# The dense stage's splits moved into the merge, the first query product moved ahead of its stage, and routing's weight splits moved off GpSimd

### What is the reference?

```python
def reference(x, mem, ...):
    mix = hybrid_mixer(x, ...)                  # three branches; sum of gates * (y_branch @ w_proj_branch), then @ w_out
    x = layer_norm(DN_ALPHA * x + mix, ln_mix_g, ln_mix_b)
    xa = memory_cross_attention(x, mem, w_q, w_k, w_v, w_o)
    x = layer_norm(DN_ALPHA * x + xa, ln_xa_g, ln_xa_b)
    ff = moe_ffn(x, router_w, router_b, w_gate, w_up, w_down)
    return layer_norm(DN_ALPHA * x + ff, ln_moe_g, ln_moe_b)

def memory_cross_attention(x, mem, w_q, w_k, w_v, w_o):      # 4 heads over 256 memory tokens
    q, k, v = x @ w_q, mem @ w_k, mem @ w_v
    p = softmax(q k^T * XA_DH ** -0.5)
    return (p @ v) @ w_o

def moe_ffn(x, w_router, b_router, w_gate, w_up, w_down):    # 16 experts, blocks of 128 rows
    expert, gate = group_limited_route(x, w_router, b_router)   # sigmoid, best of 4 groups, top 2 of its 4 experts
    # each expert's rows: silu(rows @ w_gate[e]) * (rows @ w_up[e]) @ w_down[e], weighted and summed per token
```

### What does the change do?

Four things are done, each visible in the diff. In the merge's third branch ScalarE and VectorE also split the first half of the dense weights and seven of the eight merged tiles, and the dense block splits only what is left. In the dense blocks the transposes of token groups 0 and 1 stand before the last two products. The first query product of cross attention, with its split, is issued at the end of the mixer's dense block (a high tile of its own, `xa_hi`), and the split of the second is made there too. In routing the first expert's gate weights are split by ScalarE ahead of its exponential and by VectorE between its small instructions, the up weights' remainder is made in the experts' block, the gate product is issued in the routing block, and GpSimd gathers the second expert's rows there instead of splitting.

```diff
--- before.py
+++ after.py
@@ -1503,6 +1503,8 @@
+        out_v_hi, out_v_lo, out_m_hi, out_m_lo = [psem("out_" + n_) for n_ in ("w_hi", "w_lo", "m_hi", "m_lo")]
         with ExitStack() as c2:
@@ -1513,6 +1515,14 @@
             MT = KT // 2
+            out_whi, out_mhi = ylo[:, 1], ylo[:, 2]
+            def turns_of(eng, at, turns, body):
+                if at < 2:
+                    in_turns(eng, turns, body)
+                else:
+                    for i in range(turns):
+                        body(i, i < turns - 1)
@@ -1581,8 +1591,18 @@
                                     y_hi(at + 1, next_y(at, j, i))
-                        in_turns(act, turns, body)
+                                if at == 2:
+                                    if j % 2 == 0:
+                                        k = 2 * i + j // 2
+                                        if k == 0:
+                                            act.wait_ge(wide_in[0], 16)
+                                        nc.scalar.activation(out_whi[:, k, :], wide[0][0][:, k, :], ACT.Copy).then_inc(out_v_hi, 1)
+                                    m = {2: 2 * i, 3: 2 * i + 1}.get(j, KT)
+                                    if m < KT - 1:
+                                        act.wait_ge(q_["m_done"], KT + m + 1)
+                                        nc.scalar.activation(out_mhi[:, m, :], mT[:, m, :], ACT.Copy).then_inc(out_m_hi, 1)
+                        turns_of(act, at, turns, body)
@@ -1598,6 +1618,11 @@
                             for j in range(4):
+                                if at == 2:
+                                    m = {3: 2 * i, 1: 2 * i - 1}.get(j, -1)
+                                    if m >= 0:
+                                        dve.wait_ge(out_m_hi, m + 1)
+                                        nc.vector.tensor_tensor(mlo[:, m, :], mT[:, m, :], out_mhi[:, m, :].bitcast(f32), ALU.subtract).then_inc(out_m_lo, 1)
                                 if at == 0:
@@ -1616,8 +1641,12 @@
                                     y_lo(at + 1, next_y(at, j, i))
-                        in_turns(dve, turns, body)
+                                if at == 2 and j % 2 == 0:
+                                    k = 2 * i + j // 2
+                                    dve.wait_ge(out_v_hi, k + 1)
+                                    nc.vector.tensor_tensor(wide[0][1][:, k, :], wide[0][0][:, k, :], out_whi[:, k, :].bitcast(f32), ALU.subtract).then_inc(out_v_lo, 1)
+                        turns_of(dve, at, turns, body)
@@ -1634,10 +1663,13 @@
                 rs_in, rs_out, x_done, t_psum, t_hi, t_done = [sem(f"{tag}_{n_}") for n_ in ("rs_in", "rs_out", "x_done", "t_psum", "t_hi", "t_done")]
-                m_hi, m_lo = sem(tag + "_m_hi"), sem(tag + "_m_lo")
+                m_hi, m_lo = (out_m_hi, out_m_lo) if split_x else (sem(tag + "_m_hi"), sem(tag + "_m_lo"))
                 v_hi, v_lo = [[sem(f"{tag}_w_{n_}{h}") for h in range(2)] for n_ in ("hi", "lo")]
-                mhi = ylo[:, 0]
-                whi = [ylo[:, 1], ylo[:, 2]]
+                if split_x:
+                    v_hi[0], v_lo[0] = out_v_hi, out_v_lo
+                have_m, have_w = (KT - 1, KT) if split_x else (0, 0)
+                mhi = ylo[:, 2]
+                whi = [ylo[:, 1], ylo[:, 0]]
                 with nc.Block() as block:
@@ -1668,36 +1700,36 @@
-                        for u in range(2 * NT - 1):
+                        for u in range(2 * NT - 2):
                             product(u)
                         turned(0)
+                        product(2 * NT - 2)
+                        turned(1)
                         product(2 * NT - 1)
-                        turned(1)
                         turned(2)
-                        if after_pe:
-                            after_pe(pe, t_done, turned)
-                        else:
-                            turned(3)
+                        after_pe(pe, t_done, turned)
...
                             for k in range(KT):
-                                if h == 0:
+                                if h == 0 and k >= have_m:
                                     nc.scalar.activation(mhi[:, k, :], mT[:, k, :], ACT.Copy).then_inc(m_hi, 1)
-                                nc.scalar.activation(whi[h][:, k, :], wide[h][0][:, k, :], ACT.Copy).then_inc(v_hi[h], 1)
+                                if h or k >= have_w:
+                                    nc.scalar.activation(whi[h][:, k, :], wide[h][0][:, k, :], ACT.Copy).then_inc(v_hi[h], 1)
                         if split_x:
...
                             nc.scalar.activation(xres[:, n, :], xres[:, n, :], ACT.Copy, scale=ALPHA).then_inc(ax, 1)
+                        if split_x:
+                            xa_g.split_hi(act, 0, 0, xa_hi)
                         for u in range(2 * NT):
...
                             nc.scalar.activation(dst[:, 4 * a:4 * a + 4, n * P:(n + 1) * P], v3(psum[(4 + u) % 8][:, :]), ACT.Copy).then_inc(t_hi if split_x else t_done, 1)
-                        if after_act:
-                            after_act(act)
+                        after_act(act)
@@ -1711,11 +1743,12 @@
                             for k in range(KT):
-                                if h == 0:
+                                if h == 0 and k >= have_m:
                                     dve.wait_ge(m_hi, k + 1)
                                     nc.vector.tensor_tensor(mlo[:, k, :], mT[:, k, :], mhi[:, k, :].bitcast(f32), ALU.subtract).then_inc(m_lo, 1)
-                                dve.wait_ge(v_hi[h], k + 1)
-                                nc.vector.tensor_tensor(wide[h][1][:, k, :], wide[h][0][:, k, :], whi[h][:, k, :].bitcast(f32), ALU.subtract).then_inc(v_lo[h], 1)
+                                if h or k >= have_w:
+                                    dve.wait_ge(v_hi[h], k + 1)
+                                    nc.vector.tensor_tensor(wide[h][1][:, k, :], wide[h][0][:, k, :], whi[h][:, k, :].bitcast(f32), ALU.subtract).then_inc(v_lo[h], 1)
@@ -1749,15 +1782,17 @@
                             dve.wait_ge(ax, n + 1)
+                            if n == NT - 1 and split_x:
+                                xa_g.split_lo(dve, nc.vector, 0, 0, xa_hi)
                             z_half(n, 0)
...
                                 x_lo(0)
+                                x_lo(1)
                             z_half(n, 1)
                             norm(n)
-                        for n in range(1, NT):
+                        for n in range(2, NT):
                             x_lo(n)
-                        if after_dve:
-                            after_dve(dve)
+                        after_dve(dve)
@@ -1781,7 +1816,23 @@
-        dense_and_norm("mix", 0, 0.5, True, load_mem)
+        xa_hi = [mid.enter_context(nc.sbuf_tensor("xa_hi", [P, KT, P], f32r))[:, :, :]]
+        xa_hi += [ylo[:, 1, 2 * b:2 * b + 2, :].rearrange("p k s -> p (k s)").rearrange("p (k c) -> p k c", k=KT) for b in (1, 0, 1)]
+        hi_v = ylo[:, 0, 0:4, :].rearrange("p a s -> p (a s)").rearrange("p (a k c) -> p a k c", a=2, k=KT)
+        xa_hi += [hi_v[:, b] for b in range(2)]
+        def first_query(pe, t_done, turned):
+            turned(NT - 1)
+            pe.wait_ge(t_done, 2 * NT)
+            xa_g.features3(pe, 0, 0, xa_hi, xhi, xlo)
+        def second_query_hi(act):
+            xa_g.split_hi(act, 1, 0, xa_hi)
+        def second_query_lo(dve):
+            xa_g.split_lo(dve, nc.vector, 1, 0, xa_hi)
+        dense_and_norm("mix", 0, 0.5, True, load_mem, first_query, second_query_hi, None, second_query_lo)
@@ -1794,9 +1845,7 @@
-            hi = [ylo[:, 1, 2 * b:2 * b + 2, :].rearrange("p k s -> p (k s)").rearrange("p (k c) -> p k c", k=KT) for b in range(2)]
-            hi_v = ylo[:, 0, 0:4, :].rearrange("p a s -> p (a s)").rearrange("p (a k c) -> p a k c", a=2, k=KT)
-            hi = hi + hi + [hi_v[:, b] for b in range(2)]
+            hi = xa_hi
             memhi, memlo = [ylo[:, 2, 4 * b:4 * b + 4, :].rearrange("p k s -> p (k s)").rearrange("p (k c) -> p k c", k=KT) for b in range(2)]
@@ -1852,7 +1901,6 @@
-                    product(0, 0)
                     pe.wait_ge(mem_in, 32)
@@ -1907,8 +1955,6 @@
                     act.sem_inc(q_["o_done"], 2)
-                    for j in range(2):
-                        g.split_hi(act, j, 0, hi)
                     take(0, 0)
@@ -1938,8 +1984,7 @@
-                    for j in range(3):
-                        g.split_lo(dve, nc.vector, j, 0, hi)
+                    g.split_lo(dve, nc.vector, 2, 0, hi)
                     for k2 in range(4):
@@ -1984,8 +2029,9 @@
             tab = b3("tab", [P, 8])
-            lg_psum, e_done, oh_done, rk_psum, first_oh, x0_psum, x0_hi, x0_done, list_in, list_psum, chain, x2_st, w0_hi, w0_lo = [sem("q_" + n_) for n_ in
```

(55 more changed lines are left out.)

### What did one profiled run look like?

How to read it: one execution, slowest core, us unless ns; L and a number is a source line. 1 busy time by engine, 2 the same in 40 slices (tenths; PEclk the granted TensorE clock), 3 DMA queues, 4 the chain that set the end, 5 groups by cost and what they waited for, 6 DMA issues and landing times. The chain is left out here.

```text
span 1703.4 us, 25869 instructions
## 1 busy us (share of the span) xinstructions
PE 1548.8 (91%) x9770; PEld 1294.1 (76%) x9786; DVE 1000.7 (59%) x1450; ACT 701.9 (41%) x1235; POOL 352.1 (21%) x256
## 2 busy tenths in 40 slices
PE   8999799996999999999899998979989389999990
PEld 8999688885877777777788887768768278888870
DVE  5433356775556666653434434643354769999995
ACT  3222233432344444443322223234451157777762
POOL 0333114541344333443000000100001410000005
PEclk8999899998999999999999999989999699999995
DMA  8322112220211111111333334253203689999944
GB/s 265 78 74 74 50 50 74 74 62 13 75 50 51 43 47 51 50 51 51 123 88 99 97 89 148 110 173 103 70 2 110 235 285 398 398 398 401 398 186 161
DMA packets 219731, 228.08 MB, mean 134 GB/s; under 512 B 9601, under 2 KB 165377, under 8 KB 219521
## 3 DMA queue, kind: packets, MB, share of 16 engines
q1 hardware_dynamic: 216336, 214.89, 38.4%
q0 software_dynamic: 3312, 12.06, 1.9%
HBM read 210.68 MB, written 16.25 MB: 133 GB/s over the span
## 5 line engine op out<-in xcount | busy, mean ns | idle before, releaser
L258 PE MATMUL bank<-xres_lo,ring_lo 128*128 128x512 f32 x1088 | 409.9, 413 | 5.1 <-DVE ring_lo L246 5.1
L258 PEld LDWEIGHTS bank<-xres_lo,ring_lo 128*128 128x128 f32 x1088 | 206.0, 189 | 49.6 <-DVE ring_lo L246 5.5
L258 PE MATMUL bank<-xT_lo,ring_lo 128*128 128x512 f32 x448 | 176.2, 393 | 0.0
L258 PE MATMUL bank<-m_yhi,ring_lo 128*128 128x512 f32 x384 | 123.9, 397 | 6.1 <-DVE yT_lo L1592 6.1
L241 ACT ACTIVATE ring_lo<-ring 128x1024 fp32r<-128x1024 f32 x80 | 84.4, 1057 | 94.9 <-PE bank L258 91.5
L246 POOL TENSOR_TENSOR ring_lo<-ring,ring_lo 128x1024 fp32r<-128x1024 f32 x36 | 85.9, 2386 | 152.2 <-ACT ring_lo L241 152.2
L273 PE MATMUL bank<-ring_lo,xres_lo 128*128 128x256 f32 x384 | 108.8, 283 | 0.0
L246 DVE TENSOR_TENSOR ring_lo<-ring,ring_lo 128x1024 fp32r<-128x1024 f32 x44 | 54.2, 1236 | 74.2 <-ACT ring_lo L241 73.7
L258 PE MATMUL bank<-yT_lo,ring_lo 128*128 128x512 f32 (+1 forms) x256 | 94.4, 369 | 0.0
L258 PEld LDWEIGHTS bank<-xT_lo,ring_lo 128*128 128x128 f32 x448 | 85.2, 190 | 11.7
L258 PEld LDWEIGHTS bank<-m_yhi,ring_lo 128*128 128x128 f32 x384 | 73.4, 191 | 23.0 <-issue 6.3
(11 more groups left out here) (459 smaller groups left out, 3970.6 us busy)
## 6 DMA issues: line engine op xcount, KB each, us to landing
ring<-in_mix_w_in SPq DMA_DIRECT2D x104, 512.0 KB, 3.9
yT<-in_moe_w_gate SPq DMA_DIRECT2D x8, 2048.0 KB, 13.3
yT<-in_moe_w_up SPq DMA_DIRECT2D x8, 2048.0 KB, 14.5
w<-in_moe_w_gate SPq DMA_DIRECT2D x8, 2048.0 KB, 15.4
yT<-in_moe_w_down SPq DMA_DIRECT2D x8, 2048.0 KB, 13.4
w<-in_moe_w_up SPq DMA_DIRECT2D x8, 2048.0 KB, 14.9
w<-in_moe_w_down SPq DMA_DIRECT2D x8, 2048.0 KB, 13.0
expert_rows<-e_ye SPq DMA_DIRECT2D x16, 512.0 KB, 10.4
```

Of the source, the lines that this page charges most:

```text
L258: ins = nc.tensor.matmul(psum[j % 2][:, 0:cols], a, b[:, k, :], start=(k + m == 0), stop=(k == KT - 1 and m == 2))
```

### How fast was the old version?

| | us |
|---|---|
| median of 3 executions | 1707.5 |
| lowest and highest | 1704.73, 1712.82 |
| profiled execution, its own time | 1705.28 |
| its span in the profile | 1703.4 |
| TensorE matmul busy | 1548.8 (91%) |
| VectorE busy | 1000.7 (59%) |
| ScalarE busy | 701.9 (41%) |
| GpSimd busy | 352.1 (21%) |

### What was predicted before the run?

Each stretch was bound differently: routing by VectorE's chain of small instructions, the experts' block by TensorE's pace. Terms -16.7 + 1 - 1 - 3 + 2 = -17.7 us gave 1689 us, range 1682 to 1696.

### Faster or slower?

The edit saved 1.1% of the run time.

The changed kernel takes 1689.07 us (median of 4 runs, 1688.09 to 1689.77) against 1707.16 us (4 runs, 1704.73 to 1712.82). The ratio is 0.9889, with a 95% interval of 0.9864 to 0.9914: 18.1 us, or 1.1%, faster. The profiled execution has a span of 1687.5 us, 15.9 us less than before.

The account below looks back on a forecast made before the run.

Parts of the forecast that it names:

- the main step: Routing: without GpSimd's eight splits, eight VectorE instructions in the chain drop from 2.25 to 0.17 us each, -16.7 us.
- Gain that arrives: Experts' block: it runs at TensorE's pace, so what is gained ahead of it arrives at the end.
- VectorE's four splits and the late exponential: Routing: two splits before the chain, two in waits for TensorE; exponential up to a microsecond later; +1 us.
- Gate product ahead of the barrier: Routing to experts: starts once row lists are done, delays the barrier; up product waits for VectorE's first split; -1 us.
- First query product early: End of mixer's dense block: starts when the last norm is transposed and split, near 1117 us; -3 us.
- Transposes of two token groups before the last products: Dense blocks: transposes set before the last product delay both final norms by about 1 us each; +2 us.
- that gain becomes a wait, 0 us: Mixer's dense block: early splits speed the first product, but product two needs weights landing at 1067.1 us; 0 us.
- The way to slower: Routing: VectorE's 2.26 us has another cause and stays, its four splits and late exponential exposed; 1714 us, slower at 0.02.

Follow-up runs that it names:

- the routing part alone: Kernel before with only the change's routing and experts' block parts; merge, mixer's dense block, transposes' order and first query product as before: 1691.37 us, ratio 0.9908.

### Why was the prediction right?

The time was forecast at 1689 us and measured at 1689.07 us, and the main step held in mechanism and in size. The closeness is partly rounding: the forecast's own sum, 17.7 us off a median of 1707.5 us, gives 1689.8 us; the measured gain is 18.1 us. One step missed, by 2.3 us, and several small terms made up for it; that they nearly cancel is luck.

**Main cause of the outcome: GpSimd's splits had held up VectorE.** In routing TensorE waits for a chain of small VectorE instructions. Before, eight of them took 2.24 to 2.29 us each while GpSimd made eight subtractions of about 2.3 us, and the next of the same kind took 0.17 us. With GpSimd's work gone all eight take 0.17 to 0.19 us, and the stretch from the chain's start to the instruction behind the eight shrank from 19.45 to 2.80 us: 16.65 us, forecast as 16.7 us (8 x 2.08 us, which is 16.64 us). With four spare subtractions of GpSimd added to the changed kernel, four other instructions of the chain took 2.19 to 2.29 us, the chain got 8.2 us longer and the kernel took 1697.27 us instead of 1689.07 us, near 4 x 2.1 us. So one subtraction of GpSimd costs the chain one instruction that lasts as long as the subtraction. GpSimd itself is not slowed (2.32 us for one subtraction beside the chain, 2.38 to 2.42 us for single ones elsewhere): the second waits. Elsewhere in the changed kernel, instructions of VectorE with one input in PSUM run at full speed in the middle of a GpSimd subtraction, and those with two inputs in SBUF, where the tiles lie, wait for its end. The Trainium skill, page "SBUF — State Buffer", section "Who interferes with whom", states this as a rule: a VectorE instruction with two inputs in SBUF contends with a GpSimd instruction that reads SBUF, over a shared read interface, and the second to issue blocks fully. The traces agree: 0.17 us free, 2.2 to 2.3 us behind a subtraction.

**Gain that arrives.** All of it did: 16.5 us at the second expert's rows, 17.1 us at the end of the span. The experts' block runs at TensorE's pace, with TensorE busy in nearly every slice, and is moved as a whole.

**VectorE's four splits and the late exponential, forecast +1 us.** The exponential did come late: it starts at 1321.18 us, 0.8 us behind the end of the router's product at 1320.39 us, because ScalarE is still splitting; before it started at once (1319.06 behind 1319.02 us). The start of the chain still moved by -0.2 us relative to the last dense product. The router's product itself starts 8.6 us behind that product's sum instead of 9.4 us, since fewer transposes are left behind it, and this pays for the exponential. The stretch from the instruction behind the eight to the first expert's rows became 1.0 us longer in the changed kernel, but 0.1 us shorter with the routing part alone, which has the same splits. The splits are therefore not what cost it. The 34 matmuls of the first half of the row product took 6.5 us at a granted clock of 0.57 in the changed kernel, against 5.4 us at 0.70 before and 5.3 us at 0.71 with the routing part alone. Why the clock came up later there stays open.

**Gate product ahead of the barrier, forecast -1 us.** From the first expert's rows to the second expert's rows: 21.63 us before, 19.99 us in the changed kernel, 21.55 us with the routing part alone. It is worth between 0.1 and 1.6 us, and which depends on the clock that TensorE has in the up product: 1.00 in the changed kernel, 0.77 with the routing part alone. From the instruction behind the eight to the second expert's rows the changed kernel gains 0.6 us (38.82 to 38.22 us), where the forecast had nothing net.

**First query product early, forecast -3 us.** From the last product's sum to the first head's maximum 37.68 us became 35.14 us: -2.5 us. The product starts 4.2 us earlier relative to that sum (7.7 instead of 12.0 us behind it), and 1.7 us are given back: 1.0 us is a wait at the barrier, which now follows the product, and 0.7 us is the product itself, more of whose matmuls run at the lower clock.

**Transposes of two token groups before the last products, forecast +2 us.** From the fourth to the eighth sum they cost 0.8 us in the mixer's dense stage (23.16 to 23.94 us) and 0.8 us in the second (23.16 to 23.93 us). What the forecast left out is that fewer transposes are then left behind the last product: in the second stage this brings back the 0.8 us by which the router's product starts sooner.

**The step that missed: "that gain becomes a wait, 0 us".** The distances here are counted from the moment at which VectorE starts on the product for the merge's last tile. The early splits of the merged tiles and of the first half of the weights were taken to be neutral, as the mixer's second dense product needs weights that land at 1067.1 us either way. The landing was right: it lies 13.4 us behind that moment after and 13.5 us before. What was left out is what a wait in one piece does to TensorE. The first product now ends early, TensorE stands still for 4.5 us, and its next 13 matmuls run at a granted clock of 0.50, at 0.42 us each instead of 0.23 us: the fourth of the eight products ends 2.3 us later than before. With the splits put back into the dense block, everything else as changed, it ends 2.5 us earlier again (31.82 against 34.33 us). The early splits were thus a loss and not neutral: with them put back the profiled execution is 2.9 us shorter from that moment to its end (629.76 against 632.65 us). The medians, 1688.35 and 1689.07 us, do not separate the two.

**How it adds up.** Against the forecast the early splits cost 2.3 us more, the query product brought 0.5 us less and the transposes cost 0.4 us less. The exponential, the splits and the gate product together came out at -0.8 instead of 0 us. Another 0.3 us came in attention and 0.7 us behind the second expert's rows; the runs show no cause for these two. This leaves 17.1 us by the traces, where 17.7 us were forecast.

**The way to slower** needed VectorE's 2.26 us to have another cause; the trace after and the run with four spare GpSimd subtractions rule that out.

Of the whole, then, routing brings the gain: with its part of the change alone the kernel takes 632.53 us from the merge's last tile to the end, with all parts 632.65 us, before 649.78 us. Its median of 1691.37 us leaves open whether the other parts are worth a microsecond or two in either direction, since executions differ by more (1053.62 and 1058.27 us) before they reach the changed stretch, with the same source up to there.

### What carries over to other kernels?

Before giving work to an idle GpSimd, look at what VectorE does in that time: one 2.3 us subtraction there makes a 0.17 us instruction with two inputs in SBUF last 2.3 us, which is little beside large tiles and ruinous in a chain of small dependent instructions. The sign in a profile is a run of small instructions that all last as long as GpSimd's, next to the same operation at a tenth of the time. And work made early is worth nothing if the next thing needed comes no earlier. Here it turned scattered waits into one of 4.5 us, TensorE started behind it at its lower clock, and 2.5 us were lost.

### What did the runs show of the hardware that was not expected?

Which VectorE instructions are held up depends on where their inputs lie. The changed kernel has GpSimd splits in its earlier stages too. Timeline, GpSimd then VectorE, at two places:

```profile
283.05 2.42 POOL L246 TENSOR_TENSOR ring_lo<-ring,s_hi 128x1024 fp32r<-128x1024 f32 x1 [7.23 <-ACT s_hi L241]
...
283.95 0.75 DVE L825 SCALAR_TENSOR_TENSOR s_acc<-bank,cw_s,s_acc 128x509 f32<-128x509 f32 x1
```

```profile
488.53 2.38 POOL L246 TENSOR_TENSOR ring_lo<-ring,ring_lo 128x1024 fp32r<-128x1024 f32 x1 [3.55 <-ACT ring_lo L241]
...
489.94 0.99 DVE L1358 TENSOR_TENSOR g_wkb<-g_rk,beta 128x4 f32<-128x4 f32 x1
490.85 0.16 DVE L1359 TENSOR_TENSOR g_wkd<-g_rk,ekw 128x4 f32<-128x4 f32 x1
```

L825 reads a bank of PSUM and one tile of SBUF (`cw_s` is its scalar); it starts 0.9 us into the subtraction, ends before it and takes its usual 0.75 us, as it does at 217.84 us where GpSimd is idle. L1358 reads two tiles of SBUF, four elements each, 1.4 us into the subtraction: it ends at 490.93 us, the subtraction at 490.91 us, and it takes 0.99 us instead of the 0.17 us that it took at 456.25 us; the next one, behind the subtraction, takes 0.16 us. In routing a second tensor that is a broadcast of a constant counts as well: with the four spare subtractions added, an instruction that reads a small tile and the constants `cst` took 2.23 us.

Two inputs are not needed. An addition of a constant to a single tile of SBUF, four elements for each partition, waited too:

```profile
68.27 4.74 POOL L246 TENSOR_TENSOR ring_lo<-ring,r_hi 128x1024 fp32r<-128x1024 f32 x2 [8.47 <-ACT r_hi L241]
...
71.16 1.87 DVE L563 TENSOR_SCALAR r_var<-r_mv 128x4 f32<-128x4 f32 x1
```

It ends at 73.03 us, GpSimd's second subtraction at 73.01 us. The same happens at 113.36 and 155.53 us (1.86 and 1.87 us); at 197.70 us, with GpSimd idle, the instruction takes 0.17 us.

A stall of TensorE of 4.5 us was followed by 13 matmuls at a granted clock of 0.50, at 0.42 us each instead of 0.23 us, a loss of 2.5 us on top of the stall.
